# Reciprocals of the softmax sums in a three-mixer diffusion backbone: from ScalarE to VectorE

## What was changed

The logarithm and the exponential that ScalarE ran on the sums of each unit are gone. VectorE runs one reciprocal on them, ahead of its multiplications: in B and C from the bank to the buffer `rcb`, in A in place in the bank, after the copy of the values. TensorE, which waited for the logarithm before it wrote B's bank of sums anew, waits for the reciprocal.

```diff
@@ def wait_values(pe, l, st):
                 if st.g == 0:
                     pe.wait_ge(AND.sem, AND.at("c", l, 7))
                 else:
-                    pe.wait_ge(LND.sem, LND.at("den", l, "B", st.g - 1))
+                    pe.wait_ge(RCP.sem, RCP.at(l, "B", st.g - 1))
...
                 if st.g == 0:
-                    pe.wait_ge(LND.sem, LND.at("den", l, "B", 7))
+                    pe.wait_ge(RCP.sem, RCP.at(l, "B", 7))
@@
-        def act_epilogue(act, l, ip):
-
-            st = STEPS[ip]
-            g = st.g
-            den = ps[:, dbank(st), :]
-            out = den if st.mix == "A" else rcb[:, :]
-            act.wait_ge(PVD.sem, PVD.at(l, ip))
-            if st.mix == "B" and g or st.mix == "C":
-                act.wait_ge(AND.sem, AND.at("o", l, st.mix, g - 1) if g else AND.at("o", l, "B", 7))
-            act.activation(out=out, in_=den, func=AF.Ln).then_inc(LND.sem, LND.done("den", l, st.mix, g))
-            act.wait_ge(LND.sem, LND.at("den", l, st.mix, g))
-            act.activation(out=out, in_=out, func=AF.Exp, scale=-1.0).then_inc(RCP.sem, RCP.done(l, st.mix, g))
@@ def act_attention(act, l):
-                if ip >= 3 and STEPS[ip - 3].last:
-                    act_epilogue(act, l, ip - 3)
@@ def dve_epilogue(dve, l, ip):
+            den = ps[:, dbank(st), :]
             if st.mix != "A":
+                dve.wait_ge(PVD.sem, PVD.at(l, ip))
+                if st.mix == "C" or g:
+                    dve.wait_ge(AND.sem, AND.at("o", l, st.mix, g - 1) if g else AND.at("o", l, "B", 7))
+                dve.reciprocal(out=rcb[:, :], in_=den).then_inc(
+                    RCP.sem, RCP.done(l, st.mix, g))
                 dve.wait_ge(RCP.sem, RCP.at(l, st.mix, g))
                 dve.tensor_tensor(out=OT((4 if st.mix == "B" else 8) + st.j, c0, c1), in0=ps[:, 4 + g % 2, :],
                                   in1=rcb[:, :], op=ALU.mult).then_inc(AND.sem, AND.done("o", l, st.mix, g))
...
             dve.tensor_copy(out=dst[:, :, :], in_=ps[:, 4:6, :]).then_inc(AND.sem, AND.done("c", l, g))
             dve.wait_ge(AND.sem, AND.at("c", l, g))
+            dve.wait_ge(PVD.sem, PVD.at(l, ip))
+            dve.reciprocal(out=den, in_=den).then_inc(
+                RCP.sem, RCP.done(l, "A", g))
             dve.wait_ge(RCP.sem, RCP.at(l, "A", g))
```

## The computation

```python
h = rmsnorm(x, g_norm1[l]) * (1.0 + m[1]) + m[0]
qa, ka, va, qb, kb, vb, qc, kc, vc, gates = project(h, w_in[l], b_gate[l])
oa = diff_attention(qa, ka, va, lam, lam_init, g_subln[l])   # A: softmax1 - lam * softmax2, then RMSNorm of each head
ob = gqa_attention(rmsnorm(qb), rmsnorm(kb), vb)             # B: 8 heads, 2 key heads
oc = neighbourhood_attention(qc, kc, vc, ...)                # C: windows of 8 x 16 (latents), dense (prompts)
x = x + m[2] * merge(oa, ob, oc, gates, ...)
x = x + m[5] * sq_relu_mlp(rmsnorm(x, g_norm2[l]) * (1.0 + m[4]) + m[3], w_ff1[l], w_ff2[l])

# in each mixer
p = jax.nn.softmax(s, axis=-1).astype(v.dtype)
o = einsum(p, v)
```

## Where the time went without the edit

| | |
|---|---|
| time, median of 3 runs | 3430.47 us (3427.43 to 3435.47) |
| the profiled execution's own time | 3429.18 us |
| its span, slowest core | 3428.0 us (cores: 3406.6 to 3428.0) |
| TensorE busy, matmuls | 3088.3 us (90%) |
| ScalarE busy | 1753.6 us (51%) |
| VectorE busy | 1168.8 us (34%) |
| granted TensorE clock, the slowest core | 0.969 |
| the two ScalarE operations on the sums | 96 each, about 0.6 us each |

### Its profile

How to read it: one execution, slowest core, us unless ns; L and a number is a source line. 1 busy time by engine, 2 the same in 40 slices (tenths; PEclk the granted TensorE clock), 3 DMA queues, 4 the chain that set the end, 5 groups by cost and what they waited for, 6 DMA issues and landing times.

```text
span 3428.0 us, 52830 instructions; the slowest of 8 cores (3406.6 to 3428.0 us)
## 1 busy us (share of the span) xinstructions
PE 3088.3 (90%) x18880; PEld 1281.6 (37%) x18880; DVE 1168.8 (34%) x1742; ACT 1753.6 (51%) x2195; POOL 144.9 (4%) x274
## 2 busy tenths in 40 slices
PE   3988889999998888999999887999999888899998
PEld 1432234444432223444443222444444322244443
DVE  2732203442264210443145421244316432134422
ACT  3676673331278667243147866624305886652421
POOL 1000000000000000000000000000000000000000
PEclk8999999999999999999999999999999999999999
DMA  9532053477630114438743003344756210434432
GB/s 195 114 69 50 26 96 61 86 124 141 117 87 1 41 42 77 78 71 149 147 100 72 16 26 80 61 88 83 144 107 125 46 26 26 90 60 83 74 74 74
DMA packets 70040, 276.30 MB, mean 81 GB/s; under 512 B 8352, under 2 KB 19232, under 8 KB 50848
## 3 DMA queue, kind: packets, MB, share of 16 engines
q0 software_dynamic: 41952, 225.00, 37.5%
q1 hardware_dynamic: 27840, 47.93, 3.9%
HBM read 455.94 MB, written 41.94 MB: 145 GB/s over the span
## 4 chain that ended last, share of the span: by engine, by line
PE 69%; ACT 11%; DVE 7%; DMA 6%; issue 6%; ACTq 0%; DVEq 0%; another core or an unknown queue 0%; SPq 0%; POOLq 0%
PE psall L672 13%; PE psall L655 11%; PE psall L617 10%; ACT pring L800 7%; PE psall L506 5%; PE psall L624 5%; PE psall L551 4%; PE psall L474 4%; PE psall L558 4%; PE psall L450 3%; PE psall L638 3%; DMA arena<-rbx 3%; PE psall L547 2%; PE psall L472 2%; PE psall L501 2%
## 5 line engine op out<-in xcount | busy, mean ns | idle before, releaser
L800 ACT ACTIVATE pring<-psall,sm_s 128x1024 bf16<-128x1024 f32 x864 | 941.6, 1113 | 357.7 <-PE psall L506 344.4
L655 PE MATMUL psall<-hT_s,wring 128*128 128x512 bf16 x2048 | 455.7, 383 | 18.6 <-ACT hT_s L725 11.4
L672 PE MATMUL psall<-arena,wring 128*128 128x512 bf16 x2048 | 451.8, 379 | 0.0
L506 PE MATMUL psall<-arena 64*128 64x256 bf16 (+1 forms) x2560 | 347.7, 322 | 38.5 <-ACT pring L800 18.4
L617 PE MATMUL psall<-hT_s,wring 128*128 128x512 bf16 x1536 | 362.9, 379 | 0.0
L558 PE MATMUL psall<-pring,ones 128*64 128x256 bf16 (+1 forms) x2560 | 351.2, 325 | 0.0
L709 ACT ACTIVATE sqb<-xT_s 128x512 bf16<-128x512 f32 x144 | 89.3, 627 | 504.7 <-DVE xT_s L1138 465.9
L851 ACT ACTIVATE tf<-psall,sm_s 128x512 f32<-128x512 f32 x192 | 132.0, 688 | 352.8 <-PE psall L617 352.8
L867 ACT ACTIVATE tf<-psall 128x512 f32<-128x512 f32 x256 | 152.4, 595 | 290.6 <-PE psall L655 285.3
L655 PEld LDWEIGHTS psall<-hT_s,wring 128*128 128x128 bf16 x2048 | 200.3, 98 | 264.0 <-issue 33.0
L672 PEld LDWEIGHTS psall<-arena,wring 128*128 128x128 bf16 x2048 | 199.2, 98 | 238.2
(11 more groups left out here) (104 smaller groups left out, 2584.0 us busy)
## 6 DMA issues: line engine op xcount, KB each, us to landing
wring<-w_ff POOLq DMA_DIRECT2D x64, 1024.0 KB, 8.5
wring<-w_mod POOLq DMA_DIRECT2D x48, 1024.0 KB, 13.6
wring<-w_gb POOLq DMA_DIRECT2D x48, 768.0 KB, 7.0
wring<-w_qkv POOLq DMA_DIRECT2D x28, 1024.0 KB, 10.4
arena<-rbx POOLq DMA_DIRECT2D x32, 768.0 KB, 8.4
nv<-stage SPq DMA_DIRECT2D x72, 256.0 KB, 2.3
nkT<-stage SPq DMA_DIRECT2D x72, 256.0 KB, 2.1
wring<-w_o POOLq DMA_DIRECT2D x8, 1024.0 KB, 8.3
```

What stands on the lines that cost most here:

```text
L506: i = pe.matmul(ps[:, 2 * (ip % 2) + x, o:o + n], KT(st.mix, 0 if st.mix == "B" else st.j, kt * 128, (kt + 1) * 128)[p, :], QT(st.mix, st. ...
L655: i = pe.matmul(bank(("F", l, j, h)), wv[:, k, jj * 128:(jj + 1) * 128], hT[:, k, h * 512:(h + 1) * 512], start=k == 0, stop=k == 7)
L672: i = pe.matmul(bank(("E", l, c, h)), wv[:, j, :], arena[:, j * 1024 + h * 512:j * 1024 + (h + 1) * 512], start=j == 0, stop=j == 31)
L800: act.activation(out=pring[:, ip % NP, :, :], in_=ps[:, 2 * (ip % 2):2 * (ip % 2) + 2, :], func=AF.Exp, bias=smc("mb", STEPS[ip].col), sca ...
```

## A guess before measuring

Three handovers in attention, not total busy time, were taken to decide. With a division of 3.9 us, B's 93 us and A's 32 us sum to 125 us, C adding nothing: 3555 us, range 3510 to 3600.

## Timing with the edit

The edit cost 5.1% of the run time.

The kernel became slower: the ratio to the kernel before is 1.0512, with a 95% interval of 1.0487 to 1.0537, or 176 us on 3429 us.

The account below looks back on a forecast made before the run.

Parts of the forecast that it names:

- The boundary of B: Mixer B, 32 boundaries: TensorE waits for a whole division of length r, about r − 1.0 us more each, 93 us.
- Idle that lowers TensorE's granted clock would add a little: TensorE's clock: idle time that lowers it adds a little to the forecast; no size was given.
- Mixer A's chain: Mixer A, 16 pairs of units: the division delays the chain to TensorE's next unit, r − 1.9 us each, 32 us.
- Mis-sized: the division: VectorE's reciprocal over 512 columns: six to eight passes, 3.4 to 4.4 us, likeliest 3.9 us.
- Mixer C: Attention's mixer C: it alternates banks and should gain or lose nothing.

## Review

### Why the prediction was wrong

It forecast 3555 us (3510 to 3600) and slower; the kernel took 3606 us, 176 us more than before. The direction and the price of the waits that it named held; it took the cost of the clock for small, and it left out one place altogether.

**The main cause.** In mixer B, TensorE cannot open the next unit's sums until the single PSUM bank has been read. The logarithm read it in 0.61 us; the division takes 3.36 us, at 32 boundaries. With B's reciprocals alone put back on ScalarE, the kernel took 3473 us: B's division is 135 of the 176 us, 75 of them the waits themselves and 60 the matmuls that run at half clock behind them. A run that kept all divisions on VectorE, but freed the bank by a copy of 0.69 us and cut B's division into four pieces between the other evictions, took 3474 us. The work moved to VectorE thus costs B next to nothing by itself (607.7 us for its four stretches against 605.9); what costs is that TensorE stands behind it.

**The boundary of B: right.** It was priced as the division's length less 1.0 us of other matmuls. At the measured 3.36 us that is 32 × 2.36 = 76 us. When the wait was filled with matmuls whose results are thrown away, so that the clock stayed up, B was 75 us longer than with B's reciprocals on ScalarE. The idle time that the trace puts down to this wait grew somewhat more, from 14.2 to 99.7 us.

**The step that failed: "Idle that lowers TensorE's granted clock would add a little".** It added 60 us. On the slowest core the granted clock in B, 0.99 or 1.00 of full speed in each layer before, was 0.85 to 0.89. Behind one wait of 2.71 us, for instance, it was at 0.50 for about 7 us, and three matmuls of 512 columns took 1.46 us instead of 0.82. Before, half clock came behind two of B's waits on that core; now it came behind 30 of 32. With 384 filler matmuls in these waits the kernel was about 62 us faster and B 60 us shorter, with the clock in B back at 0.98. The sum counted waits at full speed only; the rise in TensorE's busy time for the same instructions (73.6 us, of which 64 in B: from 499.2 to 563.4 us) is the sign of the missing term.

**The term that was left out: layer 0.** The prediction counted handovers inside B, from B to C and in A. It left out that VectorE takes its work in order, and that in layer 0's A it also adds the bias to eight blocks of modulation columns for which TensorE waits. Standing behind the division and the multiplications, these additions made TensorE wait 21.4 us instead of 4.8, and A of layer 0 grew by 25 us against 4 in the other layers. With the blocks four steps earlier, that A took 134.3 us instead of 157.6 and the kernel 3580 us. About 22 us of the miss are this (the 25 less the 4 that A grew in any layer).

**Mixer A's chain: right.** A pair of units was to grow by the division's length less 1.9 us, so 1.5 us at 3.36; in one pair of layer 1 it grew from 29.24 to 30.75 us. That is 24 us in 16 pairs. Both halves moved as forecast: odd copy to even copy grew by 2.97 us (length less 0.7, so 2.66, was forecast), even to odd shrank by 1.46 (1.2 was forecast), and TensorE's waits for the square grew from 2.5 to 34.4 us. The stages show 3.7 us a layer in A and 2.6 us in B, where A's last pair is finished: 25 us. No run put A's division back alone, so this rests on the traces.

**Mis-sized: the division.** It was estimated at 3.9 us from the copy's rate and took 3.36. With that length the same reasoning gives about 100 us, so the forecast of 125 stood nearer to the truth than its reasons did; that was luck, as this error of 25 us made up for part of what was missing. The Trainium skill, "VectorE: DVE Perf Modes", "First, the fixed hardware budget", gives the reciprocal as an iterative division with a repeat count of 8. Read as eight passes of 0.53 us for 512 columns (a copy of 1,024 takes 1.22 us, a multiplication of 512 takes 0.69), that would be an estimated 4.3 us or more; the measured 3.36 us decides.

**Mixer C: nearly right.** No gain or loss was forecast, as its sums alternate between two banks; it became 5.7 us shorter, and no run shows why.

The account, by the mean of eight cores: 75 + 60 us in B, 25 in A's chain, 22 in layer 0, −6 in C and 3 elsewhere make 179 us; the time of the slowest core grew by 176.

**A second constraint, hidden in the result.** With the copy alone and the division in one piece, 74 of the 146 us came back, not 146. TensorE then met VectorE again at bank 7, the projections of C, whose eviction stood behind the same division (3.58 us in one wait). Cutting the division removed that too. The bank of sums was the first constraint, and not the only one.

### What to carry to other kernels

When work moves to an engine that takes several times as long for it, ask first who waits for its end: here 3.36 us against 0.61 us, on an engine with two thirds of its time free, held TensorE at a single buffer, and a cheap copy that frees the buffer plus a division in small pieces took the cost away. Price an idle stretch of TensorE by what comes behind it as well: 75 us of waits brought another 60 us through half-rate matmuls. And a long instruction delays everything behind it in its engine's order, so look for small operations that others wait for, such as evictions and the bias of a few columns, and put them ahead of it or between its pieces.

### What the runs showed of the hardware

- A reciprocal of 128x512 in float32 took 3.358 us from PSUM and 3.352 us from SBUF, and one of 128x128 took 0.896 us: 6.4 ns for each further column, (3352 − 896) / 384, against about 1.0 ns for a copy or multiplication, (1224 − 692) / 512.
- Waits of TensorE as short as 2.71 us were followed by half clock in most cases: on the slowest core, within 3 us behind 22 of 24 waits of 2.71 to 2.87 us and behind all 8 of 3.90 to 4.36 us. The fall can come late: behind the wait of 2.71 us at 1235.0 the granted clock was still 1.00 for 1.5 us, then 0.50 until 1243.3. The same length did not always do it: behind the wait of 2.71 us that ended at 1361.3 the clock stayed at 1.00.
- Nor does the wait alone decide: before, behind a wait of 1.10 us at B's first boundary, the clock fell to 0.50 in layers 0 and 1 and stayed at 1.00 in layers 2 and 3. Behind B's shorter waits, of 0.54 us and less, it did not fall, and in B as a whole it was 0.99 to 1.00.
- Added matmuls can shorten a kernel: 12 more a boundary, 384 in all, took about 62 us off.
